# Hybrid convolution and attention layer: convolution taps by pieces, other filling of the attention units

**Trace summary.** One profiled execution on the slowest core, in us unless ns is written; L12 is line 12 of the kernel. 1 busy time (PEld: TensorE's weight loads), 2 busy tenths in 40 slices (PEclk: granted clock), 3 DMA queues, 4 the chain that ended last, 5 costly groups with the idle time before them and its releaser, 6 DMA issues.

```text
span 970.0 us, 15602 instructions; the slowest of 8 cores (968.5 to 970.0 us)
## 1 busy us (share of the span) xinstructions
PE 908.5 (94%) x5904; PEld 502.7 (52%) x5904; DVE 467.8 (48%) x643; ACT 389.6 (40%) x556; POOL 84.4 (9%) x101
## 2 busy tenths in 40 slices
PE   3999999999999999999889999999999999999960
PEld 2796855458586675455344444444444444444430
DVE  3233546645365455654654455443533333334894
ACT  0103268652654328657722222222222222224992
POOL 4000000000000000000000000000000000000675
PEclk9999999999999999999899999999999999999995
DMA  9994120111201121112122221221572222002662
GB/s 132 158 164 70 23 44 13 23 23 27 41 13 23 23 34 23 23 23 45 22 45 44 44 38 29 44 39 20 103 166 39 39 39 38 1 1 66 221 227 117
DMA packets 21497, 55.82 MB, mean 58 GB/s; under 512 B 1712, under 2 KB 9904, under 8 KB 21040
## 3 DMA queue, kind: packets, MB, share of 16 engines
q0 software_dynamic: 18832, 45.36, 26.0%
q1 hardware_dynamic: 2592, 9.46, 3.2%
HBM read 83.39 MB, written 8.39 MB: 95 GB/s over the span
## 4 chain that ended last, share of the span: by engine, by line
PE 83%; DVE 5%; issue 4%; ACT 4%; DMA 1%; POOL 1%; ACTq 0%; DVEq 0%; POOLq 0%
PE pp L409 77%; PE pp L603 4%; PE pp L575 3%; DMA xO<-xo 1%; DVE sd L785 1%; DVE ys L760 1%; ACT junk L763 1%; ACT Uacc L631 1%; ACT PT L581 1%; DVE aT L639 1%; ACT ob L787 1%; POOL ob L795 0%; DVE rz L635 0%; ACT junk L766 0%; DVE acc L534 0%
## 5 line engine op out<-in xcount | busy, mean ns | idle before, releaser
L409 PE MATMUL pp<-xO,wr 128*128 128x512 bf16 x2432 | 544.9, 381 | 5.9 <-DVE Uacc L624 4.3
L409 PEld LDWEIGHTS pp<-xO,wr 128*128 128x128 bf16 x2432 | 235.0, 98 | 288.9 <-issue 16.9
L581 ACT ACTIVATE PT<-pp 128x1024 bf16<-128x1024 f32 x96 | 93.0, 1022 | 90.3 <-PE pp L575 85.1
L409 PE MATMUL pp<-wr,xO 128*128 128x256 bf16 x768 | 87.9, 276 | 16.5 <-DMA xO<-xo 16.5
L329 POOL DMA_DIRECT2D wr<-ws x54 | 29.0, 537 | 772.8 <-PE pp L409 611.7
L409 PEld LDWEIGHTS pp<-wr,xO 128*128 128x128 bf16 x768 | 81.3, 119 | 22.3 <-issue 16.7
L427 DVE CAST V<-pp 128x512 bf16<-128x512 f32 (+1 forms) x70 | 47.7, 683 | 89.5 <-PE pp L409 89.4
L624 DVE TENSOR_TENSOR Uacc<-Uacc,pp 128x512 f32<-128x512 f32 x64 | 52.9, 869 | 56.3 <-PE pp L603 56.0
L590 DVE TENSOR_TENSOR PT<-PT,mk_bf 128x1024 bf16<-128x1024 bf16 x96 | 65.4, 691 | 27.8 <-ACT PT L581 25.9
L730 DVE TENSOR_TENSOR mS<-pp,gcS 128x512 f32<-128x512 f32 x32 | 22.1, 691 | 117.4 <-PE pp L409 117.4
L443 ACT ACTIVATE KT<-pp 128x512 bf16<-128x512 f32 x72 | 41.5, 583 | 78.5 <-PE pp L409 78.3
(11 more groups left out here) (57 smaller groups left out, 709.1 us busy)
## 6 DMA issues: line engine op xcount, KB each, us to landing
wr<-ws POOLq DMA_DIRECT2D x42, 512.0 KB, 6.3
xt<-xtok SPq DMA_DIRECT2D x16, 512.0 KB, 4.1
out<-ob POOLq DMA_DIRECT2D x16, 512.0 KB, 3.5
xO<-xo POOLq DMA_DIRECT2D x4, 1024.0 KB, 27.2
xH<-xh POOLq DMA_DIRECT2D x4, 1024.0 KB, 56.5
wr<-ws POOLq DMA_DIRECT2D x8, 384.0 KB, 5.9
wo<-wo POOLq DMA_DIRECT2D x2, 1024.0 KB, 20.2
wr<-ws POOLq DMA_DIRECT2D x4, 256.0 KB, 3.9
```

Source lines behind the costliest of these rows:

```text
L409: inst = e.matmul(ps[bank][:, c0:c0 + n], lhs[k], rhs[k], start=(k == 0), stop=(k == len(lhs) - 1))
L581: S.add("act", lambda e: e.activation(out=PT[h][:, :], in_=pp[h][:, :], func=AF.Exp), writes=[("PT", h)], banks=[2 * h, 2 * h + 1])
```

**Old kernel.**

| | before |
|---|---|
| time, median of 3 runs | 971.83 us (971.56 to 971.84) |
| span of the profiled execution | 970.0 us (cores: 968.5 to 970.0) |
| TensorE matmuls busy | 908.5 us, 94% |
| VectorE busy | 467.8 us, 48% |
| ScalarE busy | 389.6 us, 40% |
| GpSimd busy | 84.4 us, 9% |
| mean granted TensorE clock, slowest core | 0.979 |
| chain that ended last | TensorE 83%, VectorE 5%, issue 4%, ScalarE 4% |

**Task.**

```python
proj = jnp.einsum('bsd,de->bse', x, w_in)          # 9 sections
q, k, v, g_att, h_c, b_c, c_c, g_conv, gate_logits = jnp.split(proj, idx, axis=-1)
# attention: 3 groups of 8 heads, (window, dilation) = (128,1), (512,4), (2048,16)
...
mix = jax.nn.softmax(jnp.stack(lses), axis=0)      # over the groups
att = jnp.sum(mix[..., None] * outs, axis=0).reshape(b, s, ATT_OUT_WIDTH)
y_att = jnp.einsum('bse,ed->bsd', att * jax.nn.silu(g_att), w_att_out)
# short convolution: 3 taps over the tokens
conv = causal_short_conv(c_c * h_c, conv_w)
y_conv = jnp.einsum('bse,ed->bsd', (b_c * conv) * jax.nn.silu(g_conv), w_conv_out)
gates = jax.nn.sigmoid(gate_logits + b_gate)
g_c, g_a = jnp.split(gates, 2, axis=-1)
out = jnp.einsum('bsd,de->bse', g_c * y_conv + g_a * y_att, w_o)
return layer_norm(DN_ALPHA * x + out, ln_g, ln_b)
```

**Modification.** The convolution of a channel block was done in whole rows: all projections h, then all c, one scaling and two taps over 2048 tokens, then all gates. It is now done in pieces of 512 tokens, h, c, gate and b of one piece in turn, with hS, acc and sg as two buffers of 512 each; the two halo columns of h and c share one bank. The attention gate projections move from the unit of dilation 16 to the head of the filling of the undilated unit behind it. There (units 3, 6 and 9) the copies of Q go to VectorE. The last unit gets the gates of the last head pair and 25 of the 34 jobs of convolution blocks 0 and 1, where it had block 0 alone. Of V's second half for dilation 16, 6 and 10 block pairs are done in units 6 and 7, where it was 8 and 8.

```diff
@@ -238,10 +238,10 @@
         o_v1 = take(NBLK[0] * 768)
         V = [at(f"V{g}", o, [128, NBLK[g] * 384], BF16) for g, o in enumerate((o_v1, o_v4, o_v16))]
         o_t = o_v16
-        hS = at("hS", o_t, [128, TOK + 2], F32)
-        chS = at("chS", o_t + 8224, [128, TOK + 2], F32)
-        acc = at("acc", o_t + 16448, [128, TOK], F32)
-        sg = at("sg", o_t + 24640, [128, TOK], F32)
+        chS = at("chS", o_t, [128, TOK + 2], F32)
+        hS = [at(f"hS{i}", o_t + 8224 + 2048 * i, [128, 512], F32) for i in range(2)]
+        acc = [at(f"acc{i}", o_t + 12320 + 2048 * i, [128, 512], F32) for i in range(2)]
+        sg = [at(f"sg{i}", o_t + 16416 + 2048 * i, [128, 512], F32) for i in range(2)]
         uT.append(at("uT7", o_t + 32832, [128, TOK], BF16))
         assert o_t + 32832 + 4096 <= o_v1
         KT = [at(f"KT{i}", take(8192), [128, 2 * TOK], BF16) for i in range(2)]
@@ -291,7 +291,7 @@
         n_fin = [("gatt", m) for m in range(4)] + [("rz", 0), ("rz", 1)]
         n_att = n_V[0] + n_KT + n_QT + n_PT + n_U + n_fin + ["mk"]
         HD = [0] + [2 + 512 * w for w in range(4)]
-        n_conv = [("hS", d0) for d0 in HD] + [("chS", d0) for d0 in HD] + [("acc", w) for w in range(4)] + [("sg", w) for w in range(4)]
+        n_conv = [("chS", d0) for d0 in HD] + [(k, i) for k in ("hS", "acc", "sg") for i in range(2)]
         S.over([("aT", 3, h, m) for h in range(2) for m in range(4)], n_xH)
         S.over([("uT", cc, w) for cc in range(7) for w in range(4)], n_xH)
         S.over([("uT", 7, w) for w in range(4)] + n_conv, n_V[1] + n_V[2])
@@ -442,7 +442,7 @@
             i_ap = ps[b][:, 0:n].rearrange("p (l r) -> p r l", r=d)
             S.add("act", lambda e: e.activation(out=o_ap, in_=i_ap, func=AF.Copy), writes=[("KT", s % 2, ti)], banks=[b])
 
-        def q_job(s, w):
+        def q_job(s, w, dve=False):
             hp, ui = divmod(s, 3)
             g = GORD[ui]
             d = DILS[g]
@@ -454,8 +454,12 @@
             used(u)
             o_ap = QT[s % 2][:, :].rearrange("p (r l) -> p r l", r=d)[:, :, 512 * w // d:512 * (w + 1) // d]
             i_ap = ps[b][:, 0:512].rearrange("p (l r) -> p r l", r=d)
-            S.add("act", lambda e: e.activation(out=o_ap, in_=i_ap, func=AF.Copy, scale=0.125),
-                  writes=[("QT", s % 2, w)], banks=[b])
+            if dve:
+                S.add("dve", lambda e: e.tensor_scalar(out=o_ap, in0=i_ap, scalar1=0.125, scalar2=None, op0=ALU.mult),
+                      writes=[("QT", s % 2, w)], banks=[b])
+            else:
+                S.add("act", lambda e: e.activation(out=o_ap, in_=i_ap, func=AF.Copy, scale=0.125),
+                      writes=[("QT", s % 2, w)], banks=[b])
 
         def g_job(hp, w):
             u = ("ga", hp)
@@ -473,10 +477,10 @@
         def v_jobs(half, g, pairs):
             return [job(4.0 * len(p), v_job, half, g, p) for p in pairs]
 
-        def qk_jobs(s):
+        def qk_jobs(s, dve=False):
             d = DILS[GORD[s % 3]]
             nt = len(ktiles(d))
-            return [job(8.0 * ktiles(d)[ti][3] / 512, k_job, s, ti) for ti in range(nt)] + [job(8.0, q_job, s, w) for w in range(4)]
+            return [job(8.0 * ktiles(d)[ti][3] / 512, k_job, s, ti) for ti in range(nt)] + [job(8.0, q_job, s, w, dve) for w in range(4)]
 
         def g_jobs(hp):
             return [job(8.0, g_job, hp, w) for w in range(4)]
@@ -484,60 +488,53 @@
 
         def conv_jobs(cc):
             uh, ug = ("hc", cc), ("gb", cc)
-            tiles = [(xP, 0, 2, 0, ["xP"])] + [(xO, 512 * w, 512, 2 + 512 * w, [("xO", w)]) for w in range(4)]
-            allch = [("chS", t[3]) for t in tiles]
-            allacc = [("acc", w) for w in range(4)]
-
-            def h_job(t):
-                src, c0, n, d0, pieces = t
-                W, wres = weight(uh, 256)
-                b = next_bank()
-                proj(b, [W[:, k, 0:128] for k in range(8)], [src[:, k, c0:c0 + n] for k in range(8)], n, reads=[wres] + pieces)
-                used(uh)
-                S.add("act", lambda e: e.activation(out=hS[:, d0:d0 + n], in_=ps[b][:, 0:n], func=AF.Copy),
-                      writes=[("hS", d0)], banks=[b])
-
-            def c_job(t):
-                src, c0, n, d0, pieces = t
-                W, wres = weight(uh, 256)
-                b = next_bank()
-                proj(b, [W[:, k, 128:256] for k in range(8)], [src[:, k, c0:c0 + n] for k in range(8)], n, reads=[wres] + pieces)
-                used(uh)
-                S.add("dve", lambda e: e.tensor_tensor(out=chS[:, d0:d0 + n], in0=ps[b][:, 0:n], in1=hS[:, d0:d0 + n], op=ALU.mult),
-                      reads=[("hS", d0)], writes=[("chS", d0)], banks=[b])
-                if t is not tiles[-1]:
-                    return
-                w0, w1, w2 = (cst[:, cc * 3 + i:cc * 3 + i + 1] for i in range(3))
-                S.add("act", lambda e: e.activation(out=acc[:, :], in_=chS[:, 2:TOK + 2], func=AF.Copy, scale=w2),
-                      reads=allch + ["cst"], writes=allacc)
-                S.add("dve", lambda e: e.scalar_tensor_tensor(out=acc[:, :], in0=chS[:, 1:TOK + 1], scalar=w1, in1=acc[:, :],
-                                                              op0=ALU.mult, op1=ALU.add),
-                      reads=allch + allacc + ["cst"], writes=allacc)
-                S.add("dve", lambda e: e.scalar_tensor_tensor(out=acc[:, :], in0=chS[:, 0:TOK], scalar=w0, in1=acc[:, :],
-                                                              op0=ALU.mult, op1=ALU.add),
-                      reads=allch + allacc + ["cst"], writes=allacc)
+            w0, w1, w2 = (cst[:, cc * 3 + i:cc * 3 + i + 1] for i in range(3))
+
+            def mm(u, off, src, sl, pieces, c0=0, b=None):
+                W, wres = weight(u, 256)
+                b = next_bank() if b is None else b
+                rhs = [src[:, k, sl] for k in range(8)]
+                proj(b, [W[:, k, off:off + 128] for k in range(8)], rhs, sl.stop - sl.start, c0=c0, reads=[wres] + pieces)
+                used(u)
+                return b
+
+            def halo_job():
+                b = mm(uh, 0, xP, slice(0, 2), ["xP"])
+                mm(uh, 128, xP, slice(0, 2), ["xP"], c0=2, b=b)
+                S.add("act", lambda e: e.activation(out=hS[1][:, 0:2], in_=ps[b][:, 0:2], func=AF.Copy), writes=[("hS", 1)], banks=[b])
+                S.add("dve", lambda e: e.tensor_tensor(out=chS[:, 0:2], in0=ps[b][:, 2:4], in1=hS[1][:, 0:2], op=ALU.mult),
+                      reads=[("hS", 1)], writes=[("chS", 0)], banks=[b])
+
+            def h_job(w):
+                b = mm(uh, 0, xO, slice(512 * w, 512 * w + 512), [("xO", w)])
+                S.add("act", lambda e: e.activation(out=hS[w % 2][:, :], in_=ps[b][:, :], func=AF.Copy), writes=[("hS", w % 2)], banks=[b])
+
+            def c_job(w):
+                b = mm(uh, 128, xO, slice(512 * w, 512 * w + 512), [("xO", w)])
+                d0, i = HD[1 + w], w % 2
+                ch, ac = [("chS", d0), ("chS", HD[w])], [("acc", i)]
+                S.add("dve", lambda e: e.tensor_tensor(out=chS[:, d0:d0 + 512], in0=ps[b][:, :], in1=hS[i][:, :], op=ALU.mult),
+                      reads=[("hS", i)], writes=ch[0:1], banks=[b])
+                S.add("act", lambda e: e.activation(out=acc[i][:, :], in_=chS[:, d0:d0 + 512], func=AF.Copy, scale=w2),
+                      reads=ch[0:1] + ["cst"], writes=ac)
+                for (o, wt) in ((1, w1), (2, w0)):
+                    S.add("dve", lambda e, o=o, wt=wt: e.scalar_tensor_tensor(out=acc[i][:, :], in0=chS[:, d0 - o:d0 - o + 512], scalar=wt,
+                                                                              in1=acc[i][:, :], op0=ALU.mult, op1=ALU.add),
+                          reads=ch + ac + ["cst"], writes=ac)
 
             def s_job(w):
-                W, wres = weight(ug, 256)
-                b = next_bank()
-                sl = slice(512 * w, 512 * (w + 1))
-                proj(b, [W[:, k, 0:128] for k in range(8)], [xO[:, k, sl] for k in range(8)], 512, reads=[wres, ("xO", w)])
-                used(ug)
-                S.add("act", lambda e: e.activation(out=sg[:, sl], in_=ps[b][:, :], func=AF.Silu), writes=[("sg", w)], banks=[b])
+                b = mm(ug, 0, xO, slice(512 * w, 512 * w + 512), [("xO", w)])
+                S.add("act", lambda e: e.activation(out=sg[w % 2][:, :], in_=ps[b][:, :], func=AF.Silu), writes=[("sg", w % 2)], banks=[b])
 
             def b_job(w):
-                W, wres = weight(ug, 256)
-                b = next_bank()
-                sl = slice(512 * w, 512 * (w + 1))
-                proj(b, [W[:, k, 128:256] for k in range(8)], [xO[:, k, sl] for k in range(8)], 512, reads=[wres, ("xO", w)])
-                used(ug)
-                S.add("dve", lambda e: e.tensor_tensor(out=acc[:, sl], in0=ps[b][:, :], in1=acc[:, sl], op=ALU.mult),
-                      reads=[("acc", w)], writes=[("acc", w)], banks=[b])
```

(35 more changed lines are left out.)

**Forecast.** TensorE was taken to bound the kernel until the final layer norm, its matmuls unchanged. From 971.8 us, 19.6 us of idle time and clock loss go and 6 us stay: 958.2 us, predicted as 958 us, range 951 to 967.

**After the run.** Run time went up by 0.66%.

| | before | changed |
|---|---|---|
| time, median (5 runs each, same chip) | 971.83 us | 978.59 us |
| ratio to before, 95% interval | | 1.0066 (1.005 to 1.0082) |
| span of the profiled execution | 970.0 us | 975.5 us |
| VectorE busy | 467.8 us | 482.6 us |
| ScalarE busy | 389.6 us | 398.6 us |

The change made the kernel slower by 0.66%, 6.4 us. One of the five runs of the changed kernel fell in a slower state of the chip (1007.45 us) and is left out of the ratio; the median of the other four is 978.4 us. TensorE has the same matmuls (5904 of them, busy 908.1 us in place of 908.5). What grew is its idle time and the loss to its clock, in the stretches that the prediction spoke of.

What follows compares the result with a forecast made beforehand.

Steps and rivals of the forecast that it cites:

- What TensorE could win, 19.6 us: Undilated units of first and third head pair and last unit: TensorE's idle time plus clock loss sum to 19.6 us.
- more projections per quarter leave only short waits: Last unit: each quarter gets some 12 us of projections instead of 7 us, covering the chain from scores to probabilities.
- a residue of 6 us: Some 6 us stay: short waits among four banks, more ScalarE table changes, thinner filling in dilated units losing the gates.
- The whole-row taps as the cause of the last unit's idle time: Last unit: Uacc's accumulation stood behind two whole-row taps, TensorE waited 4.3 us; pieces hold VectorE a quarter as long.
- The other undilated units: Undilated units before the last: gates add 7 us of matmuls; Q's copies on VectorE leave ScalarE's load about equal.
- The strongest way to slower: Undilated units: table loads and in-order VectorE-ScalarE waits stall TensorE each quarter, clock falls, 975 us; slower given 0.04.

**Why the prediction was wrong.**

The forecast was 958 us, faster by 14 us; the kernel became slower by 0.66% (978.6 beside 971.8 us).

**Main cause.** The new filling of the attention units, not the convolution by pieces. With the whole-row convolution kept and the new filling alone the kernel took 1.0064 times the time of before; with the pieces alone and the filling of before, 0.999 times. The filling puts Silu jobs (attention gates and convolution gates) in quarters in which ScalarE also has the Exps of the scores and the finalizing of the quarter before (Ln and Exp on ScalarE, then three products on VectorE). ScalarE changes its table between them, 1.28 us each, 12 times in the last unit in place of 5. These changes lie in a chain: finalizing on ScalarE, its products on VectorE, the c product (projection c times h) behind them, the base of the taps on ScalarE, a Silu behind that, and the bank that TensorE needs. With Copy in place of Silu in the last unit, and nothing else changed, the kernel took 969.4 us, and TensorE's idle time there (mean of the cores) fell from 10.1 to 3.8 us. With the base of the taps on VectorE, and all 12 table changes kept, it took 972.0 us. As ratios to the kernel before these are 0.9966 and 0.9992, beside 1.0066 with the whole change. Both cuts lie in one chain; they were not run together, and their gains (9.7 and 7.2 us) cannot be taken to add. The number of table changes alone does not rank the kernels: the pieces with the old filling had 9 and lost nothing, the whole-row taps with the new filling had 8 and lost 6.2 us.

**What TensorE could win, 19.6 us: right.** The prediction summed idle time and clock loss of three units (the undilated ones of the first and third head pair, called 3 and 9, and the last) from one core's stretches. The mean of the eight cores is 19.8 us.

**The step that failed: that more projections per quarter leave only short waits, a residue of 6 us.** The prediction held that some 12 us of projections in each quarter of the last unit cover the chain from scores to probabilities. They are there (56 matmuls in 12.25 us), and TensorE nowhere waits for the mask any more. But the filling is itself work that ScalarE and VectorE must clear from four banks, and their lists are in program order: behind those 56 matmuls TensorE waited 2.55 us for a c product and 2.12 us for a copy, and later in the unit 4.1 us for a Silu. The prediction counted ScalarE's load and not where its instructions stand. The term that it left as a residue, 6 us, measured 26.5 us.

**The whole-row taps as the cause of the last unit's idle time: half right.** The 4.3 us wait for the add into Uacc, behind two whole-row taps, went when the taps were cut into pieces. With the pieces alone, 3.8 us for Silus and 3.6 us for the b product came in its place, and the time changed by 1 us at most. The wait went with the new filling and whole-row taps too, and there 4.7 us for a Silu came. Nor does a tap by pieces hold VectorE for a quarter of the time, as the prediction had it: it took 0.75 us where the whole row took 2.35 us, about a third.

**The other undilated units: wrong sign.** The prediction expected the gates' 7 us of matmuls to fill the gaps of units 3 and 9, with ScalarE's load about equal. The load did not grow (ScalarE was busy 42.3 us of the 60 us around unit 3, where it had been 45.0 us), and the waits for the mask went. Yet the idle time of both units rose from 5.6 to 9.9 us. On ScalarE in unit 3 of the changed kernel the fourth gate falls into the quarter of the first finalizing:

```profile
153.29 1.28 ACT L471 ACT_TABLE_LOAD   x1
154.58 0.60 ACT L471 ACTIVATE gatt<-pp 128x512 f32<-128x512 f32 x1
155.07 0.59 ACT L443 ACTIVATE KT<-pp 128x512 bf16<-128x512 f32 x1
155.68 1.28 ACT L628 ACT_TABLE_LOAD   x1
156.98 0.63 ACT L628 ACTIVATE Uacc<-Uacc 64x512 f32<-64x512 f32 x1
...
159.72 0.60 ACT L443 ACTIVATE KT<-pp 128x512 bf16<-128x512 f32 x1
```

and TensorE's timeline:

```profile
156.61 1.90 PE L409 MATMUL pp<-xO,wr 128*128 128x512 bf16 x8
160.46 1.89 PE L409 MATMUL pp<-xO,wr 128*128 128x512 bf16 x8 [1.95 <-ACT KT L443]
...
175.99 0.62 PE L572 MATMUL pp<-QT,KT 64*128 64x128 bf16 x12 [1.88 <-DVE QT L458]
```

The second copy of K waits from 155.7 to 159.7 us behind the table change for Ln and a whole finalizing, and the gate with a table change of its own (153.29) stands ahead of both. The wait for Q, 1.88 us, is behind the finalizing's products on VectorE:

```profile
173.61 1.41 DVE L636 TENSOR_TENSOR aT<-Uacc,rz 64x512 bf16<-64x512 f32 x2
175.04 0.69 DVE L458 TENSOR_SCALAR QT<-pp 128x512 bf16<-128x512 f32 x1
```

With these gates back in the units of dilation 16 and Q's copies back on ScalarE both units idled 5.6 us again. With Q's copies alone put back they idled 9.3 us, so the engine of the copies is a side matter.

**The strongest way to slower: in the main, this is what happened.** The prediction named table loads and in-order waits between the two engines, in each quarter of the undilated units, with 975 us; it gave faster a chance of 0.92, which left too little for this. The waits came, though not in each quarter: one for K and one for Q in units 3 and 9, none in unit 6, four of 1.0 to 4.1 us in the last. The kernel before showed the pattern already: in its last unit TensorE waited 4.3 us for a bank because two whole-row taps stood ahead of the add that freed it. The same question, asked of the new order, would have raised that chance. In it each piece crosses from VectorE to ScalarE and back once more.

**How the loss splits.** Between before and changed: units 3 and 9 idle +4.3 us and clock -1.4 us; last unit idle +2.3 us and clock +1.5 us; together 6.7 us. The -1.4 us is read from one execution of each kernel and is not shown to come from the change: in four other kernels with the same jobs in units 3 and 9 the clock cost 0.7 to 1.4 us there. With the gates of these units and Q's copies put back the kernel took 975.6 us, 1.0031 times the time of before: that took away 3.4 us, although V's copies then cost a new wait of 1.8 us. Which single job of the last unit should move was not tried.

The Trainium skill, on its page ScalarE: Activation LUTs, section Table sets: the hidden batching unit, says that functions are loaded in named sets, that copy is in every set, and that Ln and Exp have a set in common. This trace agrees: in the changed kernel one load at 477.49 us serves the Ln at 478.78 us and the Exp behind it, and no copy of hS, K or Q has a load before it but the first activation of the whole kernel, a copy of K at 26.03 us.

**What to carry to other kernels.**

Filling for an idle engine is not free of charge to the others: before moving a job, write down the in-order list of the engine that empties its bank, with its table changes, and look for what stands ahead of the instruction that frees it. Keep jobs that need one activation table out of quarters whose critical work needs another, and keep short element-wise steps of one chain on one engine; each cut alone was worth 7 to 10 us here. An undertaking of several parts is best timed part by part: here one part was worth up to 1 us and the other cost 6 us.

**What the runs showed of the hardware that was not expected.**

The loss to the clock does not follow the idle time alone, nor is it the same for the same jobs. In units 3 and 9 the kernel before idled 2.9 and 2.7 us (mean of the cores); of the 16 stretches, two units on eight cores, 6 lost 1.8 us to the clock. With the pieces alone and with the gates put back the idle times there were the same, and 5 and 5 of 16 lost it. The five kernels with the new filling and Q on VectorE idled 4.9 to 5.0 us in each unit, and 0 (the changed kernel), 3, 4, 5 and 6 of their 16 stretches lost the same 1.8 us: more idle time, and no more of the clock. In the last unit of the kernel before all eight cores lost 5.0 us; on the core shown the longest single wait was 4.3 us. With the base of the taps on VectorE, where the longest wait was 2.3 us, seven of eight lost none.
